# A two-block transformer kernel in float32: the last tile of the gated recurrence, its head norms, and the order of the output product's first units

**Profile.** How to read it: one execution, slowest core, us unless ns; L and a number is a source line. 1 busy time by engine, 2 the same in 40 slices (tenths; PEclk the granted TensorE clock), 3 DMA queues, 4 the chain that set the end, 5 groups by cost and what they waited for, 6 DMA issues and landing times.

```text
span 3347.6 us, 54446 instructions
## 1 busy us (share of the span) xinstructions
PE 3264.9 (98%) x21504; PEld 2954.4 (88%) x21504; DVE 1375.6 (41%) x2174; ACT 1043.2 (31%) x1470; POOL 1277.2 (38%) x589
## 2 busy tenths in 40 slices
PE   8999999999999999999999999999999999999999
PEld 7999988898999999999998988788888777778887
DVE  4121353477531213221263467733235678632212
ACT  4222333322332224222243322332324334332222
POOL 3434442122443444444443121444455442244443
PEclk9999999999999999999999999999999999999999
DMA  4333322133333333333222223333333433233333
GB/s 132 89 89 93 88 72 51 39 93 113 95 88 91 92 88 93 90 89 93 84 80 66 51 76 114 90 93 108 95 93 94 99 90 129 58 89 95 95 96 96
DMA packets 544843, 298.65 MB, mean 89 GB/s; under 512 B 23280, under 2 KB 528624, under 8 KB 544560
## 3 DMA queue, kind: packets, MB, share of 16 engines
q1 hardware_dynamic: 514128, 258.77, 27.4%
q10 hardware_dynamic: 30560, 37.72, 3.5%
HBM read 278.36 MB, written 16.91 MB: 88 GB/s over the span
## 4 chain that ended last, share of the span: by engine, by line
PE 89%; DVE 8%; issue 1%; ACT 1%; ACTq 0%; DMA 0%; POOL 0%; DVEq 0%; SPq 0%; POOLq 0%
PE pair L600 48%; PE pair L598 31%; PE aux L725 2%; PE aux L829 2%; PE aux L691 1%; PE aux L712 1%; DVE tmp L1577 1%; PE pair L691 1%; DVE ml L1566 0%; DVE tmp L1837 0%; PE aux L764 0%; PE aux L845 0%; PE aux L694 0%; DVE negt L1984 0%; ACTq L1344 0%
## 5 line engine op out<-in xcount | busy, mean ns | idle before, releaser
L485 POOL TENSOR_TENSOR wl<-raw,wh 128x1024 fp32r<-128x1024 f32 (+4 forms) x549 | 1218.9, 2222 | 2028.5 <-ACT wh L1030 2027.6
L1030 ACT ACTIVATE wh<-raw 128x1024 fp32r<-128x1024 f32 (+4 forms) x549 | 528.1, 964 | 460.5 <-DMA raw<-ffn_w_down 154.1
L1464 DVE TENSOR_TENSOR tmp<-pair,rstd 128x528 f32<-128x528 f32 (+1 forms) x222 | 155.6, 701 | 807.7 <-PE pair L600 500.5
L600 PE MATMUL pair<-xh,wh 128*128 128x264 f32 x3072 | 461.4, 289 | 19.6 <-DVE xl L1478 14.8
L600 PE MATMUL pair<-xl,wh 128*128 128x264 f32 x3072 | 446.9, 285 | 0.0
L600 PE MATMUL pair<-xh,wl 128*128 128x264 f32 x3072 | 440.7, 284 | 0.0
L600 PEld LDWEIGHTS pair<-xh,wh 128*128 128x128 f32 x3072 | 403.5, 190 | 28.4 <-ACT wh L1030 9.4
L600 PEld LDWEIGHTS pair<-xl,wh 128*128 128x128 f32 x3072 | 403.4, 189 | 0.0
L600 PEld LDWEIGHTS pair<-xh,wl 128*128 128x128 f32 x3072 | 400.2, 189 | 0.0
L1488 DVE SCALAR_TENSOR_TENSOR hT<-pair,hT 128x528 f32 (+3 forms) x144 | 100.8, 700 | 478.9 <-PE pair L600 275.6
L598 PE MATMUL pair<-xh,wh 128*128 128x512 f32 x1064 | 292.9, 403 | 0.0
(11 more groups left out here) (340 smaller groups left out, 3917.4 us busy)
## 6 DMA issues: line engine op xcount, KB each, us to landing
raw<-ffn_w_gu SPq DMA_DIRECT2D x176, 512.0 KB, 3.8
raw<-w_in SPq DMA_DIRECT2D x103, 512.0 KB, 3.9
raw<-ffn_w_down SPq DMA_DIRECT2D x64, 512.0 KB, 3.8
raw<-ffn_w_down SPq DMA_DIRECT2D x32, 384.0 KB, 3.4
raw<-w_out SPq DMA_DIRECT2D x24, 512.0 KB, 3.7
raw<-w_ffn_gate SPq DMA_DIRECT2D x22, 512.0 KB, 3.8
raw<-w_ffn_up SPq DMA_DIRECT2D x22, 512.0 KB, 3.7
gate_scratch<-gst ACTq DMA_DIRECT2D x32, 256.0 KB, 2.3
```

The costliest lines, as they stand in the source:

```text
L485: nc.gpsimd.tensor_tensor(wl[:, k % SPL, 0:n], raw[:, k % SPL, 0:n], wh[:, k % SPL, 0:n].bitcast(F32), ALU.subtract).then_inc(S["split_don ...
L600: mm = nc.tensor.matmul(pp[:, h, 0:th], wk, x[:, kk, t0 + h * th:t0 + (h + 1) * th], start=first, stop=last)
L1030: nc.scalar.activation(wh[:, k % SPL, 0:n], raw[:, k % SPL, 0:n], ACT.Copy).then_inc(S["split_hi"], 1)
L1464: v.tensor_tensor(halves(dst, th), psum_pair(0 if alone else k, th), halves(scale, th), ALU.mult).then_inc(S["evacuated"], 1)
```

**Timings so far.**

| | before |
|---|---|
| median of 3 runs | 3353.25 us (3350.32 to 3357.8) |
| profiled execution | 3349.41 us, its span 3347.6 us |
| granted TensorE clock, mean of the span | 0.987 of full speed |
| PE busy | 3264.9 us (98%) |
| PEld busy | 2954.4 us (88%) |
| DVE busy | 1375.6 us (41%) |
| ACT busy | 1043.2 us (31%) |
| POOL busy | 1277.2 us (38%) |
| chain that ended last | PE 89%, DVE 8%, issue 1%, ACT 1% |

**Reference program.**

```python
def hgrn2(q_in, f_in, i_in, g_in, lb, norm_w):
    ...
    def step(S, inp):                      # one chunk of the sequence
        qt, kt, vt, gt = inp
        b = jnp.cumsum(gt, axis=2)
        ...
        o = jnp.einsum('bhts,bhsv->bhtv', attn, vt) + \
            jnp.einsum('bhtk,bhkv->bhtv', qt * jnp.exp(b) * scale, S)
        S = jnp.exp(b_last[:, :, 0, :])[..., None] * S + \
            jnp.einsum('bhsk,bhsv->bhkv', kt * jnp.exp(b_last - b), vt)
        return S, o
    _, o = lax.scan(step, S0, (qc, kc, vc, gc))        # the last S is not used
    ...
    o = o * lax.rsqrt(jnp.mean(o * o, axis=-1, keepdims=True) + EPS) * norm_w.astype(f32)
    gate = jax.nn.silu(g_in.astype(f32)).reshape(B, L, HG_HEADS, HG_VDIM)
    return (o * gate).reshape(B, L, HG_WIDTH).astype(dt)

y_a = mla(...) @ w_proj_attn[l]
y_b = hgrn2(hq, hf, hi, hg, lbs[l], hg_norm[l]) @ w_proj_rec[l]
merged = jax.nn.sigmoid(ga) * y_a + jax.nn.sigmoid(gb) * y_b
h = h + merged @ w_out[l]
```

**Patch.**

1. The fifth tile makes no state: its decayed keys, their transpose, their copy, the increment and the update are left out. The high parts of the attention projection's input are copied on ACT in the fifth tile, ahead of its output's evacuation, and the projection's first unit is issued right behind the tile's output.
2. The norms' sums of squares of the four heads go to 32 partitions each of one PSUM pair (four products with 32 columns of ones), with one square root and one reciprocal for all four, and four further products with one row of ones (`hg_spread`) put each head's factor on all 128 partitions. The sums stand behind the first unit, the spreads behind units 2 to 5; DVE multiplies out of PSUM.
3. `wo` takes k-tiles 0 to 6 of unit 0, then of unit 1, then k-tile 7 of both; the other six units follow, all written out instead of in a loop of two turns. The second block uses the same function.

```diff
@@ -230,7 +230,7 @@
         GS, US, A32, SG, SQ, SQA = range(6)
         SQ2 = (SQ, GS)
         ROPED = (SQ, SQA, A32)
-        HSQ, HRMS = (SQ, SQA), (GS, SG)
+        HSQ, HRMS = (SQ, SQA, SG, US), GS
         MB = (A32, US)
 
         NORMS = 5
@@ -665,10 +665,15 @@
                         gemm(l, ub + j, 4, y, th, i, ready=(lambda kk: (S["yo_ready"], yr + kk + 1)) if j == 0 else None, t0=t0)
 
             def wo(l, ub, th, m0):
-                with pe.Fori(0, KD // 4) as i:
-                    for j in range(4):
-                        gemm(l, ub + j, KD, (mh, ml), th, i,
-                             ready=(lambda kk: (S["m_ready"], m0 + kk + 1)) if j == 0 else None)
+
+                for part in (range(KD - 1), (KD - 1,)):
+                    for j in range(2):
+                        for kk in part:
+                            if j == 0:
+                                pe.wait_ge(S["m_ready"], m0 + kk + 1)
+                            gemm(l, ub + j, KD, (mh, ml), th, part=(kk,))
+                for j in range(2, KD):
+                    gemm(l, ub + j, KD, (mh, ml), th)
 
             def attention(A, lhs_q, rhs_k, v_of, mask_of, between=None, after=None, tail=None):
                 tt, sm = A.tt, A.sem
@@ -831,15 +836,17 @@
                         if lv == 0 or lv >= 3 and lv % 2 == 1 and lv // 2 < 2 * KD:
                             gemm(l, U_GATE + lv // 2, KD, (xh, xl), T // 2, t0=t0)
                         lv += 1
+                    more_tiles = i < len(TT1) - 1
                     if i == 0:
                         pe.wait_ge(S["vt_copied"], l * 10 + 10)
                     pe.wait_ge(S["kq_ready"], l * 5 + i + 1)
                     if i >= 1:
-                        pe.wait_ge(S["s_ready"], l * 5 + i)
+                        pe.wait_ge(S["s_ready"], l * 4 + i)
                         pe.wait_ge(S["o_evac"], l * 5 + i)
-                    for h in range(HG):
-                        mm = nc.tensor.transpose(bank[3][0:sz, h * 128:(h + 1) * 128], kh[:, h, 0:sz], ident)
-                    mm.then_inc(S["kht_done"], 1)
+                    if more_tiles:
+                        for h in range(HG):
+                            mm = nc.tensor.transpose(bank[3][0:sz, h * 128:(h + 1) * 128], kh[:, h, 0:sz], ident)
+                        mm.then_inc(S["kht_done"], 1)
                     pe.wait_ge(S["merged_lv"], l * LEVELS + lv)
                     for h in range(HG):
                         mm = nc.tensor.matmul(bank[2][:, h * 128:h * 128 + sz], vtok2[0:sz, i, h * 128:(h + 1) * 128],
@@ -848,29 +855,39 @@
                             mm = nc.tensor.matmul(bank[2][:, h * 128:h * 128 + sz], Sst[:, h, :], qt[:, h, 0:sz],
                                                   start=False, stop=True)
                     mm.then_inc(S["o_done"], 1)
-                    pe.wait_ge(S["kht_copied"], l * 5 + i + 1)
-                    for h in range(HG):
-                        mm = nc.tensor.matmul(bank[3][:, h * 128:(h + 1) * 128], khT[0:sz, h, :],
-                                              vtok2[0:sz, i, h * 128:(h + 1) * 128], start=True, stop=True)
-                    mm.then_inc(S["ds_done"], 1)
+                    if more_tiles:
+                        pe.wait_ge(S["kht_copied"], l * 4 + i + 1)
+                        for h in range(HG):
+                            mm = nc.tensor.matmul(bank[3][:, h * 128:(h + 1) * 128], khT[0:sz, h, :],
+                                                  vtok2[0:sz, i, h * 128:(h + 1) * 128], start=True, stop=True)
+                        mm.then_inc(S["ds_done"], 1)
 
                 def hg_sum(h):
+
                     pe.wait_ge(S["hgsq"], l * HG + h + 1)
+                    for x in range(2):
+                        mm = nc.tensor.matmul(aux45[32 * h:32 * h + 32, x, 0:th], ones[:, 0:32], tm(HSQ[h])[:, x * th:(x + 1) * th],
+                                              start=True, stop=True)
+                    if h == HG - 1:
+                        mm.then_inc(S["hgss"], 1)
+
+                def hg_spread(h):
+
+                    pe.wait_ge(S["hginv"], l + 1)
                     if h >= 2:
-                        pe.wait_ge(S["hgrms"], l * HG + h - 1)
+                        pe.wait_ge(S["yb_in"], l * HG + h - 1)
                     for x in range(2):
-                        mm = nc.tensor.matmul((aux45, aux67)[h % 2][:, x, 0:th], ones, tm(HSQ[h % 2])[:, x * th:(x + 1) * th],
-                                              start=True, stop=True)
-                    mm.then_inc(S["hgss"], 1)
-                pe.wait_ge(S["s_ready"], l * 5 + 5)
-                hg_sum(0)
-                hg_sum(1)
-                for h in range(HG):
-                    for x in range(2):
-                        gemm(l, U_PROJ + 2 * h + x, 4, (ah[:, 0:4, :], al[:, 0:4, :]), T // 2, t0=t0,
-                             ready=(lambda kk: (S["yo_ready"], l * 8 + kk + 1)) if h == x == 0 else None)
-                        if x == 0 and 1 <= h < HG - 1:
-                            hg_sum(h + 1)
+                        mm = nc.tensor.matmul((aux67, aux45)[h % 2][:, x, 0:th], ones[32 * h:32 * h + 1, :],
+                                              tm(HRMS)[32 * h:32 * h + 1, x * th:(x + 1) * th], start=True, stop=True)
+                    mm.then_inc(S["hgb"], 1)
+                for x in range(KD):
+                    gemm(l, U_PROJ + x, 4, (ah[:, 0:4, :], al[:, 0:4, :]), T // 2, t0=t0,
+                         ready=(lambda kk: (S["yo_ready"], l * 8 + kk + 1)) if x == 0 else None)
+                    if x == 0:
+                        for h in range(HG):
+                            hg_sum(h)
+                    if 2 <= x < 6:
+                        hg_spread(x - 2)
 
                 proj(l, U_PROJ + KD, (ah[:, 4:8, :], al[:, 4:8, :]), T // 2, l * 8 + 4, t0)
                 wo(l, U_WO, T // 2, l * KD)
@@ -1231,38 +1248,31 @@
                     if i == len(TT1) - 1:
                         assert g == 2 * KD
                         gates_back(l, U_GATE, T, gates2 if T == SEQ else gates1, l)
-                    act.wait_ge(S["kht_done"], l * 5 + i + 1)
-                    nc.scalar.activation(khT[0:sz, :, :], bank[3][0:sz, :].rearrange("p (h k) -> p h k", h=HG),
-                                         ACT.Copy).then_inc(S["kht_copied"], 1)
+                    if i < len(TT1) - 1:
+                        act.wait_ge(S["kht_done"], l * 4 + i + 1)
+                        nc.scalar.activation(khT[0:sz, :, :], bank[3][0:sz, :].rearrange("p (h k) -> p h k", h=HG),
+                                             ACT.Copy).then_inc(S["kht_copied"], 1)
+                    else:
+                        act.wait_ge(S["kq_ready"], l * 5 + i + 1)
+                        for j in range(4):
+                            nc.scalar.activation(ah[:, j, t0:T1], oT[:, j, t0:T1], ACT.Copy).then_inc(S["oth"], 1)
                     act.wait_ge(S["o_done"], l * 5 + i + 1)
                     nc.scalar.activation(HQ[:, :, st:st + sz], bank[2].rearrange("p (h t) -> p h t", h=HG)[:, :, 0:sz],
                                          ACT.Copy, scale=128 ** -0.5).then_inc(S["o_evac"], 1)
 
-                def hg_square(h):
-                    nc.scalar.activation(tm(HSQ[h % 2]), HQ[:, h, :], ACT.Square).then_inc(S["hgsq"], 1)
-
-                def hg_rms(h):
-                    act.wait_ge(S["hgss"], l * HG + h + 1)
-                    nc.scalar.activation(halves(tm(HRMS[h % 2]), T1), (aux45, aux67)[h % 2][:, :, 0:T1 // 2], ACT.Sqrt,
-                                         scale=1.0 / 128, bias=eps[:, 0:1]).then_inc(S["hgrms"], 1)
-
                 act.wait_ge(S["o_evac"], l * 5 + 5)
-                act.wait_ge(S["ds_done"], l * 5 + 5)
-                hg_square(0)
-                hg_square(1)
-                for j in range(4):
-                    nc.scalar.activation(ah[:, j, t0:T1], oT[:, j, t0:T1], ACT.Copy).then_inc(S["oth"], 1)
-                hg_rms(0)
-                hg_rms(1)
+                for h in range(HG):
+                    nc.scalar.activation(tm(HSQ[h]), HQ[:, h, :], ACT.Square).then_inc(S["hgsq"], 1)
+                act.wait_ge(S["hgss"], l + 1)
+                nc.scalar.activation(halves(tm(HRMS), T1), aux45[:, :, 0:T1 // 2], ACT.Sqrt,
+                                     scale=1.0 / 128, bias=eps[:, 0:1]).then_inc(S["hgrms"], 1)
+                ahead(l, U_PROJ)
+                ahead(l, U_PROJ + 1)
                 for h in range(HG):
                     act.wait_ge(S["yb_in"], l * HG + h + 1)
-                    nc.scalar.activation(ah[:, 4 + h, :], tm(A32), ACT.Copy).then_inc(S["ybhi"], 1)
-                    if h < HG - 2:
-                        hg_square(h + 2)
-                    for x in range(2):
-                        ahead(l, U_PROJ + 2 * h + x)
-                    if h < HG - 2:
-                        hg_rms(h + 2)
```

(42 more changed lines are left out.)

**Effect.** Change in run time: -0.35%.

The changed kernel took 3335.38 us (median of 7 runs, 3329.44 to 3343.01) against 3350.32 us (7 runs, 3339.79 to 3357.8) for the kernel before: ratio 0.9965, interval 0.9954 to 0.9976. That is about 12 us or 0.35% faster (8 to 15 us). Measured again beside another set of runs it was 3338.65 us against 3348.04 us, ratio 0.9967 (0.9957 to 0.9978), about 11 us.

What follows compares the result with a forecast made beforehand. PE was taken to bound the kernel (98% busy). Fifth tile and projection stage together 7.9 and 6.8 us in the two layers, plus 7 us for the output product, sum to 21.7 us: 3331.5 us, range 3324 to 3340.

Steps and rivals of the forecast that it cites:

- The early first unit: Fifth tile, both layers: projection follows the output products at once, near 812.7 instead of 817.68, 5.0 us earlier each.
- The projection's stage: Attention projection with sums and spreads: 27.6 us instead of 30.6, saving 3.0 us in layer 0, 2.0 in layer 1.
- The output product: 12 low-weight matmuls before k-tile 6's wait save 1.4 us, clock up to 2 more; three uses 4 to 10, taken 7.
- The way to slower, stalls in the written-out code: Output product: PE stalls on longer straight-line code, 1.6 us at each of 18 units giving 3360 us; slower 0.02.

**Why the prediction was right in direction and too large in size.**

The prediction gave 3331.5 us with a range of 3324 to 3340, 21.7 us less than the 3353.25 us of the kernel before. The measured median is 3335.38 us, in the range, and the kernel is faster. The gain was smaller, 11 to 12 us by the timed ratios and 15 to 16 us by the stages (the stretches of the trace that the change touches). That the median lies in the range is in part luck: the kernel before measured 3350.32 us beside it, 2.9 us less than the prediction started from. The main cause of the gain is that PE has less to do and to wait for in two places: between the recurrence's last level and the output product it needs 4.4 and 4.3 us less in the two layers, and each of three output products is 2.5 us shorter. Put into the kernel before alone, the output product saved 7.5 us by its stages and 6.4 us in the timed runs (ratio 0.9981, 0.9972 to 0.999); the other two parts alone saved 7.3 us by their stages.

**The early first unit: right over both layers.** The prediction said that without the last tile's state the attention projection starts 5.0 us sooner in each layer. From the last level's start to the first unit it took 10.61 us in layer 0 before and 6.15 us after, 4.46 us less; in layer 1, where more of the old stretch had been at the lower clock, 5.8 us less (offset between the two traces 14.44 us at the first unit, 8.67 us at the level). Not all of this was won: about 1.6 us of it is the sums of the first two heads, which stood ahead of the first unit and now stand behind it.

**The projection's stage: the term that was mis-sized.** For the attention projection with the head norms in it the prediction counted 27.6 us instead of 30.6 (23.4 us for eight units, 2.1 us for all sums of squares, 2.1 us for all spreads, the products that put a head's factor on all partitions), so 3.0 us saved in layer 0 and 2.0 in layer 1. Measured it was 29.92 us (811.98 to 841.90), 0.6 us saved, and in layer 1 28.98 us against 28.63, 0.35 us lost. The reason is the price of a spread. A unit with a spread lasts 4.19 us and one without 3.0 (2.9 at their steady pitch), so the four spreads cost about 5 us and not 2.1. The row of 2.05 us that the estimate used held eight instructions, which are two heads: a head has two float32 products, and each shows as two instructions. So 2.1 us would have been the price of two heads. The prediction's sum has two small slips besides: eight units of 24 matmuls at 0.12 us are 23.0 us and not 23.4, and 5.0 and 2.0 us in layer 1 are 7.0 and not 6.8. The sums for their part cost 1.05 us, half of what was put down. When the spreads' operands were made float32r (a type that is rounded), two instructions a head remained, a spread took 0.43 us instead of 1.08, and the stage fell to 27.3 us: its length does hang on them. The Trainium skill's FP8 and Floating Point Precision (TensorE Precision Notes) says that true float32 takes four passes through the array; the trace agrees in kind, 1.08 us against 0.43 us with float32r for the same two products, a factor of 2.5 and not of four.

**A wait that the sum had no term for.** The new order also brought one wait in each layer: the recurrence's projection stood 0.47 us in layer 0 and 0.94 us in layer 1 for the low part of the last head, whose copy on ScalarE was queued behind the split of a weight that had not landed (3.39 us of waiting for it). In all, the recurrence's projection took 0.7 us longer in layer 0 and 1.1 us in layer 1 than before. A wait for the low weights, 0.75 to 1.4 us in each output product, was not foreseen either, but took nothing away by this trace: PE came to k-tile 6 of unit 0 at 871.28 us, just when VectorE was done with its low part (begun at 870.53, 0.75 us long), so it would have waited for that instead.

**The new norms are worth more than their stage's length says.** Compared stage by stage they seemed to bring 0.6 us. With sums, roots and reciprocals put back to the old order, one head after the other, and the early start kept, the two stretches to the output product were 4.4 us longer than in the changed kernel, and the early start was worth only 2.3 and 2.0 us. PE waited 2.75 us for VectorE ahead of the third unit, because a reciprocal of 3.45 us stood ahead of the emptying of unit 0, and its clock sank behind the wait. The kernel before had this wait too (2.13 us), so most of it is not made by the early start; the new norms remove it. What the new norms win without the early start was not run, so how far the two parts need each other is not shown.

**The output product: right.** The prediction said 1.4 us a use for the 12 matmuls of the low weights, moved ahead of the wait for k-tile 6 of the merged input, and up to 2 us more if the clock stays up, 7 us in all, taken from between 4 and 10. Measured 2.58, 2.47 and 2.50 us, 7.55 us. The granted clock of the 6 us behind the old wait was 0.72 and is 1.00 in the kernel with the new order alone. The sunken clock had cost about 1.5 us in layer 0: the 24 matmuls from 876.93 to 881.40 us took 4.5 us where 24 take 2.9 elsewhere in this stage.

**The way to slower, stalls in the written-out code,** did not come: in layer 0 units 2 to 7 follow each other every 5.80 to 5.88 us before and after. So the writing-out gains nothing in these units either; a kernel with it alone was not run.

**What was overlooked: a loss in the second block.** The stages save 15.2 and 16.3 us in two traces, the two timed ratios say 11.1 and 11.7 us (7 to 15). Kernels with the first part fell short of their stages by 2 to 7 us (with the old output product 3.7 us timed and 6.1 by stages, with the float32r spreads 13 and 20), the output product alone by 1.1 us, each timed figure uncertain by 3 to 4 us. The traces show one place that can account for it: in the sparse attention of the second block, whose code was not changed, PE waits 1.36 to 1.63 us for VectorE in all five traces with the first part and 0.67 or 0.68 us in the three without it. In the five the clock then sinks to its lower level (a granted mean of 0.57 to 0.62 over the next 6 us, against 1.00, 1.00 and 0.75), and the wait and the way from it to the output product together take 4.1 to 7.5 us longer than in the kernel before. That the loss goes with the first part (no state of the last tile, the early first unit) rests on these eight traces; no run has that part alone.

**What stays open.** Why VectorE comes later there is not known, nor whether this is all of the missing 4 us: the second block's whole stretch ahead of its output product is 736.5 and 736.7 us in the two traces without any change, 734.8 and 739.7 us in two of the changed kernel, and 732.7 to 744.0 us over all, as its rest varies by 6 us whatever the kernel.

**What to carry to other kernels.**

Read what an earlier start is worth at the end of the stage and not at its first product: here 4.5 us at the start were 2.3 us at the end under the old norms, since some work had only changed places and a wait further on grew. When a slow operation (here a reciprocal of 3.45 us) stands ahead of the emptying of a product's PSUM pair on the same engine, the product waits for it; move it behind. Before pricing a product by a row of the profile, divide the row's count by the calls that it covers: a float32 product shows as two instructions here, and that its operand has only one row did not make it cheap. Where PE must wait for the last piece of an input, work that needs only the earlier pieces belongs ahead of the wait; the clock that sank behind the old wait cost as much as the matmuls that were moved ahead of it. And follow a change into the stages that it does not touch: here one of them seems to give some 4 us back.

**What the runs showed of the hardware.**

- The sums of the four heads, eight float32 products with 32 columns of ones each, written to four groups of 32 PSUM partitions, took 1.05 us for 16 instructions (815.27 to 816.32), 0.07 us an instruction, where the instructions with 128 columns took about 0.2 us each (eight in 1.69 us, 815.99 to 817.68 in the kernel before). The Trainium skill's TensorE: Matmul & The Clock Gate (Part 3: Packing small matmuls) says that products in different column groups run at the same time and gives 2.38 times for three of them; this trace agrees, with about three times for four.
- The spreads, with one row of operand and 128 columns, got nothing of the kind: 1.08 us for a head's four instructions, 0.27 us each. Each head used another group of rows, but a unit of 24 matmuls stood between two heads, so they were never next to each other.
- The clock's rise is not at the same place from execution to execution. In two traces of one kernel, alike to 0.01 us up to 811.98 us, pairs of matmuls fell from 0.64 to 0.41 us at 812.5 us in one and at about 814.3 us in the other.
